# Moving the key scaling of a wide decay round from VectorE to GpSimd

**Profiler page.** One profiled execution on the slowest core, in us unless ns is written; L12 is line 12 of the kernel. 1 busy time (PEld: TensorE's weight loads), 2 busy tenths in 40 slices (PEclk: granted clock), 3 DMA queues, 4 the chain that ended last, 5 costly groups with the idle time before them and its releaser, 6 DMA issues.

```text
span 3261.3 us, 54512 instructions
## 1 busy us (share of the span) xinstructions
PE 3240.3 (99%) x17749; PEld 2790.7 (86%) x17749; DVE 2240.6 (69%) x3335; ACT 1744.2 (53%) x2669; POOL 296.1 (9%) x324
## 2 busy tenths in 40 slices
PE   8999999999999999999999999999999999999999
PEld 7888888888888888888888888888888888888888
DVE  7666666676755867666666677887676668666566
ACT  5444444455555655444444456775555556555554
POOL 1000000001100201000000001220222121100000
PEclk9999999999999999999999999999999999999999
DMA  6566666655555655666656656556555555555555
GB/s 234 187 196 190 188 187 189 190 177 166 173 176 186 189 175 170 190 187 188 190 186 187 190 176 192 177 189 192 170 167 161 168 161 183 181 173 179 174 172 164
DMA packets 280058, 592.46 MB, mean 182 GB/s; under 512 B 19857, under 2 KB 171665, under 8 KB 279841
## 3 DMA queue, kind: packets, MB, share of 16 engines
q1 hardware_dynamic: 278816, 587.12, 58.2%
q10 hardware_dynamic: 1152, 4.19, 0.4%
HBM read 589.14 MB, written 2.10 MB: 181 GB/s over the span
## 4 chain that ended last, share of the span: by engine, by line
PE 97%; DVE 2%; ACT 1%; issue 0%; DMA 0%; POOL 0%; SPq 0%; ACTq 0%; DVEq 0%
PE bank L593 45%; PE bank L592 11%; PE bank L595 11%; PE bank L634 8%; PE bank L636 8%; PE bank L635 8%; PE bank L853 1%; PE bank L828 1%; DVE w_low L1637 1%; DVE normed L1682 0%; PE bank L719 0%; PE bank L790 0%; ACT w_high L1124 0%; PE bank L727 0%; PE bank L841 0%
## 5 line engine op out<-in xcount | busy, mean ns | idle before, releaser
L1637 DVE TENSOR_TENSOR w_low<-w_raw,w_high 128x1024 fp32r<-128x1024 f32 (+1 forms) x1120 | 1357.3, 1221 | 564.2 <-ACT w_high L1124 545.2
L1124 ACT ACTIVATE w_high<-w_raw 128x1024 fp32r<-128x1024 f32 (+1 forms) x1120 | 1165.5, 1044 | 628.1 <-PE bank L593 345.1
L593 PE MATMUL bank<-normed,w_high 128*128 128x512 f32 x3968 | 1263.5, 397 | 11.3 <-DVE w_low L1637 10.5
L593 PE MATMUL bank<-mixed,w_high 128*128 128x512 f32 x2432 | 770.6, 396 | 2.3 <-DVE increment L1669 1.7
L593 PEld LDWEIGHTS bank<-normed,w_high 128*128 128x128 f32 x3968 | 609.8, 189 | 12.7 <-issue 10.5
L592 PE MATMUL bank<-normed,w_low 128*128 128x256 f32 x1984 | 552.6, 279 | 0.0
L595 PE MATMUL bank<-normed,w_low 128*128 128x256 f32 x1984 | 550.6, 278 | 0.0
L634 PE MATMUL bank<-w_high,normed 128*128 128x512 f32 x1152 | 463.0, 402 | 1.1 <-DVE w_low L1637 1.1
L592 PEld LDWEIGHTS bank<-normed,w_low 128*128 128x128 f32 x1984 | 372.7, 188 | 90.6
L636 PE MATMUL bank<-w_high,normed 128*128 128x512 f32 x1152 | 449.8, 390 | 0.0
L635 PE MATMUL bank<-w_low,normed 128*128 128x512 f32 x1152 | 449.2, 390 | 0.0
(11 more groups left out here) (326 smaller groups left out, 2242.8 us busy)
## 6 DMA issues: line engine op xcount, KB each, us to landing
w_raw<-w_att SPq DMA_DIRECT2D x128, 512.0 KB, 3.5
w_raw<-w_up1a SPq DMA_DIRECT2D x64, 512.0 KB, 4.2
w_raw<-w_up1b SPq DMA_DIRECT2D x64, 512.0 KB, 4.1
w_raw<-w_up2a SPq DMA_DIRECT2D x64, 512.0 KB, 4.2
w_raw<-w_up2b SPq DMA_DIRECT2D x64, 512.0 KB, 3.9
w_raw<-w_rg SPq DMA_DIRECT2D x64, 512.0 KB, 4.1
w_raw<-w_hg SPq DMA_DIRECT2D x64, 512.0 KB, 3.6
w_raw<-w_hg SPq DMA_DIRECT2D x128, 256.0 KB, 2.8
```

The source lines that it names most:

```text
L593: last = nc.tensor.matmul(banks[b][:, :], hi, x, start=starts and k == 0, stop=stop)
L1124: A_(wh[slot][:, 0:width], raw[slot][:, 0:width], ACT.Copy).then_inc(wh_done, 1)
L1637: TT(wl[slot][:, 0:width], raw[slot][:, 0:width], wh[slot][:, 0:width].bitcast(F32), ALU.subtract).then_inc(wl_done, 1)
```

**Timings so far.**

| what | value |
|---|---|
| median of 3 runs | 3263.79 us (3262.7 to 3263.82) |
| profiled execution, its own time | 3263.37 us |
| its span in the trace | 3261.3 us |
| PE busy | 99% of the span |
| DVE busy | 69% |
| ACT busy | 53% |
| POOL busy | 9%, 324 instructions |
| granted TensorE clock, mean | 1.00 |

**Computes.**

```
def hgrn2_chunkwise(q, k, v, log_f):
    ...
        b = jnp.cumsum(gc, axis=2)
        o_inter = jnp.einsum('bhtk,bhkv->bhtv', qc * jnp.exp(b), state)
        decay = jnp.exp(jnp.where(mask, b[:, :, :, None, :] - b[:, :, None, :, :], -jnp.inf))
        scores = jnp.einsum('bhtk,bhsk,bhtsk->bhts', qc, kc, decay)
        o = o_inter + jnp.einsum('bhts,bhsv->bhtv', scores, vc)
...
            q = (jax.nn.silu(hg_q).astype(jnp.float32) * HG_DK ** -0.5).reshape(bsz, s, HG_HEADS, HG_DK)
            k = -jnp.expm1(log_f)
            o = hgrn2_chunkwise(q, k.reshape(...), hg_i.reshape(...), log_f.reshape(...))
            y = jnp.concatenate([y_a, y_b], axis=-1) @ rec_w_out[j]
```

**Modification.** GpSimd gets the key scaling of all seven levels of the wide heads: the same multiplication, on the same operands, directly ahead of its query scaling, and it now signals `rescaled` too. VectorE keeps the masked copies and the weight split. Nothing else moves; the four narrow heads of the first block use other code.

```
--- before.py
+++ after.py
@@ -1908,17 +1908,6 @@
                         dve.wait_ge(dec["placed"], rounds(it, heads) + at)
                     if not isinstance(it, int):
                         dve.sem_inc(dve_passed, 1)
-                    if heads == 2 and 1 <= step < LEVELS:
-                        level = step - 1
-                        half = 1 << level
-                        n = 2 * S // (2 * half)
-                        kv = B[:, 2:4, :].rearrange("p h (n e t) -> p (h n) e t", e=2, t=half)
-                        tv = (Dm[:, 0:2, :].rearrange("p h s -> p (h s)") if level == 0 else
-                              tot[:, 2 * S - 4 * n:2 * S - 2 * n]).rearrange("p (n e) -> p n e", e=2)
-                        if level:
-                            dve.wait_ge(dec["joined"], joins(it) + level)
-                        TT(kv[:, :, 0, :], kv[:, :, 0, :], tv[:, :, 1:2].broadcast_to([P, n, half]),
-                           ALU.mult).then_inc(dec["rescaled"], 1)
                     if step in (8, 9):
                         to = S1 if step == 9 else ST[:, 0:heads, heads, :]
                         nc.vector.tensor_copy(to, b_in[:, 0:heads * P].rearrange(
@@ -2432,6 +2421,9 @@
                     pool.wait_ge(dec["round"], rounds(it, heads) + (level + 2))
                     if level:
                         pool.wait_ge(dec["joined"], joins(it) + level)
+                    kv = B[:, 2:4, :].rearrange("p h (n e t) -> p (h n) e t", e=2, t=half)
+                    PT_(kv[:, :, 0, :], kv[:, :, 0, :], tv[:, :, 1:2].broadcast_to([P, n, half]),
+                        ALU.mult).then_inc(dec["rescaled"], 1)
                     PT_(qv[:, :, 1, :], qv[:, :, 1, :], tv[:, :, 0:1].broadcast_to([P, n, half]),
                         ALU.mult).then_inc(dec["updated"], 1)
                     if level < LEVELS - 2:
```

**After the run.** The edit cost 1.0% of the run time.

The changed kernel takes 3297.47 us (median of 5 runs, 3296.91 to 3297.74) against 3263.51 us (3262.7 to 3263.82): 34.0 us more, a ratio of 1.0104 with the 95% interval [1.0094, 1.0115]. The forecast was 3295 us.

A forecast was written before the change was run, and what follows sets the result against it. TensorE, busy 99% of the span, was taken to bound the kernel. Stalls of 7 x 3.58 + 3.18 us plus 3.4 us for ScalarE's waits made 31.6 us, added to 3263.37 for 3295 us, range 3270 to 3304.

The forecast's parts named there:

- No gain to be had: Whole kernel: TensorE is busy 389.63 of 390 us in the wide heads, so relieving VectorE brings no gain.
- Rival (d): Whole kernel: relief of VectorE gives back at most 0.37 + 2.5 us, 3260.5 us; 2 in 100.
- Part 2: GpSimd's 56 added key scalings: each priced like the query scaling, 0.85 to 0.62 us for levels 0 to 5.
- Part 3: VectorE and GpSimd in a round: they exclude each other; the second ends its time alone minus 0.14 us behind.
- The step that decides: Wide-head rounds: VectorE's low split gets between GpSimd's two scalings, delaying the query scaling; 0.58 us stall in level 2.
- rival (b): Wide-head rounds: the low split gets in between only in some levels or alternate rounds; 3270 to 3284 us; 15 in 100.
- Rival (a): Wide-head rounds: GpSimd keeps its turn or the split asks too late; 3263 to 3265 us; 13 in 100.
- Rival (c): Engine handovers: 0.14 us more each, 13 us in all, or level 6 stalls too; 3303 to 3312 us; 8 in 100.
- The sum: Stalls over all iterations: 7 x 3.58 + 3.18, plus 3.4 for ScalarE's order of waits, 31.6 us.
- TensorE's round ends 0.78 behind: Wide-head rounds: TensorE's round ends 0.78 us after `compose` ends; a term of each level's stall.
- Level 6: Round behind the last level: no `compose` follows, query scaling ends near round's end + 2.34, no stall, 0.09 us to spare.
- the room of a `compose`: Wide-head rounds: `compose` may end up to 2.43 us after TensorE's previous round end before TensorE stalls.

**Why the prediction was right, point by point.**

**No gain to be had.** VectorE's busy time fell by 35.2 us and TensorE got nothing from it. The two kernels that do the change without the stall measured 3263.55 and 3263.2 us: the relief of VectorE is worth zero within the measurement. Rival (d) is out.

**Part 2, the price of a key scaling.** Taken as that of the query scaling, 0.68 us in level 2; measured 0.67, and 0.62 in level 5 (0.86 against 0.85 in level 0). The one assumption about a price that no row could show held.

**Part 3, the turn.** The step that decides held in each of the 56 rounds, the eight of level 6 included: GpSimd's second instruction lasts 1.60 to 1.83 us and none is short. With that rival (b), a part of the levels or alternate rounds, is out as well. The group of the query scaling in the trace of the changed kernel (count, then shortest, median and longest in ns):

```profile
L2427 POOL TENSOR_TENSOR work<-work,block_products x48: 1597/1620/1734, 2318.9 to 2725.2; 128x256 f32<-128x256 f32 x48
L2427 POOL TENSOR_TENSOR work<-work x8: 1828/1828/1831, 2315.0 to 2701.8; 128x256 f32<-128x256 f32 x8
```

That this is exclusion and not the length of two scalings was argued from iteration 0 and is now shown, by the split moved behind (34 us back), by one instruction instead of two (34 us back), and by the exchanged order. These runs show that the two engines exclude each other and who goes first; what in the chip makes them do so no run shows. Rival (a) needed the split to be late; in the round shown it was asked for 0.21 us ahead of the query scaling, where I had said 0.2. How little is enough shows in one round, level 2 of iteration 1, where the split came late:

```profile
2376.71 0.67 POOL L2425 TENSOR_TENSOR work<-work,block_products 128x256 f32<-128x256 f32 x1 [1.26 <-PE bank L828]
2377.34 1.73 POOL L2427 TENSOR_TENSOR work<-work,block_products 128x256 f32<-128x256 f32 x1
...
2377.32 1.22 DVE L1637 TENSOR_TENSOR w_low<-w_raw,w_high 128x1024 fp32r<-128x1024 f32 x1
```

It was recorded 0.02 us ahead of the query scaling and still went first. No round of the changed kernel has the split asked for behind the query scaling, so who would go first then is open.

The kernel before shows the same turn in the other direction, which I had overlooked. At level 6 of iteration 2 it is GpSimd that waits, while VectorE has a second instruction right behind its first:

```profile
2435.00 1.23 DVE L1637 TENSOR_TENSOR w_low<-w_raw,w_high 128x1024 fp32r<-128x1024 f32 x1
2436.14 0.84 DVE L1920 TENSOR_TENSOR work<-work,block_products 128x256 f32<-128x256 f32 x1
2436.91 0.49 DVE L1945 COPY_PREDICATED scores_t<-level_masks,bank 128x128 f32<-128x128 int32 x2
...
2435.77 0.93 POOL L2435 TENSOR_TENSOR work<-work,block_products 128x256 f32<-128x256 f32 x1 [2.26 <-PE bank L828]
```

The query scaling, asked for while the split runs, ends at 2436.70, 0.47 behind the split's 2436.23, and VectorE's key scaling ends at 2436.98, 0.28 behind that. The waiting engine went first here too, with the same 0.14 to 0.15 given back at each handover.

Two readings of Part 3 rested on rows that were not alone. The masked copies' "0.48 otherwise" had GpSimd's product beside the first of them (2423.57 to 2424.04); the row above, with GpSimd idle from 2436.70 on, has 0.49, so the conclusion stands. And the product's 0.47 already held a wait for VectorE's key scaling: it ended 0.15 behind it, and in the changed kernel the product takes 0.29.

Rival (c), full blocking, would have cost 13 us more; both handovers of a round gave their 0.14 us back (1.07 = 1.21 - 0.14 and 0.53 = 0.68 - 0.15).

**The sum.** GpSimd's first instruction of an iteration marks it; its starts in the changed kernel are

```profile
2310.90 1.27 POOL L2413 TENSOR_TENSOR work<-work 128x512 f32<-128x512 f32 x1 [102.26 <-ACT work L1319]
2364.57 1.28 POOL L2413 TENSOR_TENSOR work<-work 128x512 f32<-128x512 f32 x1 [12.42 <-ACT work L1319]
2420.07 1.28 POOL L2413 TENSOR_TENSOR work<-work 128x512 f32<-128x512 f32 x1 [12.41 <-ACT work L1319]
2475.48 1.28 POOL L2413 TENSOR_TENSOR work<-work 128x512 f32<-128x512 f32 x1 [12.42 <-ACT work L1319]
```

and in the kernel before

```profile
2311.23 1.28 POOL L2424 TENSOR_TENSOR work<-work 128x512 f32<-128x512 f32 x1 [102.24 <-ACT work L1319]
2361.72 1.28 POOL L2424 TENSOR_TENSOR work<-work 128x512 f32<-128x512 f32 x1 [12.42 <-ACT work L1319]
2412.69 1.28 POOL L2424 TENSOR_TENSOR work<-work 128x512 f32<-128x512 f32 x1 [12.42 <-ACT work L1319]
```

The written-out iteration lost 53.67 - 50.49 = 3.18 us, the 3.18 of the sum. That it agrees to the hundredth is partly luck: by levels it lost 0.84, 0.64, 0.47, 0.41, 0.39 and 0.43, against 0.84, 0.62, 0.50, 0.44, 0.40 and 0.38 in the sum. The first loop iteration lost 55.50 - 50.97 = 4.53, of which 0.08 is the late split of its level 2. The next one lost 55.41 - 50.97 = 4.44, where the sum has 3.58 + 6 x 0.08 = 4.06. By levels it lost 1.02, 0.88, 0.70, 0.63, 0.62 and 0.59. Seven times 0.38 is 2.7 us, about the 2.4 us by which 31.6 fell short of 34.0.

**The term that was too small** is "TensorE's round ends 0.78 behind". That row came from step 1, which waits for `composed` alone; steps 2 to 7 check `placed` behind it, in the loop with a register instruction in between. The changed kernel shows 0.85 there (2435.12 to 2435.97) and 0.78 in iteration 0, where the waits are constants (its query scaling ends at 2324.35):

```profile
2324.38 0.51 ACT L1275 ACTIVATE work<-work 128x128 f32<-128x128 f32 x2 [2.22 <-POOL work L2427]
```

```profile
2324.94 0.73 PE bank L828 x4
```

(2324.89 to 2325.67). I had priced this very effect on ScalarE (0.08; measured 2434.61 - 2434.49 = 0.12 against 0.03 in iteration 0) and overlooked it on TensorE. Exchanging both pairs of waits gave back 5.4 us of the 5.9 forecast for both, 6.2 in the loop less 0.6 in iteration 0.

**Level 6** did not stall: the six rounds ending 2428.00 to 2447.45 in iteration 2 (and the one before, 2423.76, 0.08 ahead of GpSimd's first key scaling) take 4.45 us more than before, from E to E, and the iteration 4.44. The last of these rounds in the chain, and level 6 behind it:

```profile
2446.73 0.72 PE bank L828 x4
...
2448.17 1.60 POOL L2427 TENSOR_TENSOR work<-work,block_products 128x256 f32<-128x256 f32 x1
...
2450.06 0.60 PE L823 MATMUL bank<-work 128*128 128x128 f32 x4
```

The query scaling ends at 2449.77, E + 2.32, where the sum had E + 2.34. But the 0.09 us to spare was measured against the room of a `compose`, which does not stand here. Step 8 (line 823) needs no `compose`; it starts at 2450.06, as far behind the last round as in the kernel before (2.63 us by the records of the matmuls), so the time to spare was 0.29 us.

**The forecasts for the profile**: query scalings of 1.5 to 1.9 us were 1.60 to 1.83; the splits of levels 0 to 5 started 0.44 to 0.77 behind the round's end and lasted 1.22 to 1.43, where I had said some 0.6 and 1.3 to 1.5 (behind level 6 they lasted up to 1.67); the waits of the weight loads came to 37.2 + 6.6 us, where I had said more than 20; TensorE's busy share in the stretch 400.87 of 423 us = 95% where I had said 93%. The share came out higher because the records of the matmuls cover a part of the stall. A round's records, without a stall in the kernel before and with one in the changed kernel:

```profile
2422.16 0.61 PE L828 MATMUL bank<-work 128*128 128x128 f32 x4
...
2431.35 0.71 PE L828 MATMUL bank<-work 128*128 128x128 f32 x4 [0.61 <-ACT work L1275]
```

The round is recorded 0.10 us longer. And the matmul ahead of the stall is recorded for 0.39 us, of which the next record, 0.23 later, otherwise covers the last 0.16. Together this is 0.26 us in 48 rounds, 12 of the 34 us.

**What to carry to other kernels.**

An engine that is 9% busy can still be the wrong place for one more instruction: ask not how long its instructions take alone, but who gets in between them. When VectorE and GpSimd share a stretch, look in the trace for a GpSimd record that is longer than its twins, find the VectorE instruction that ends just before it, and count how much of the consumer's room the longest such instruction would take. If two GpSimd instructions have one consumer, make them one, or let VectorE's long instruction wait for the second. Where an instruction in a hardware loop waits for several semaphores with values from registers, check last the one that is released last; with constant values the opposite order was the faster one here, so look at the trace.

**What was not expected of the hardware.**

A wait that is checked behind the one released last is not free when its value sits in a register: 0.08 to 0.09 us on ScalarE and 0.07 to 0.08 on TensorE, per round. When the values are constants it cost nothing, and checking last the one released last cost 0.06 to 0.07 us on each of the two engines. And the gap between two GpSimd instructions that follow each other without a wait, whose records even overlap by 0.04 us, was enough for VectorE's low split of 1.2 us whenever it was waiting: it got in 56 times of 56. No other long VectorE instruction stood in this place.
